# Inverse roots on ScalarE, row buffers for the first pass's results, and another order of VectorE's sums in a trunk layer on eight cores

### What does this kernel compute?

```python
def rms_norm(x, g):
    return x * rsqrt(mean(x * x, axis=-1) + 1e-6) * g

# per sequence: 16 meta tokens, then x of 2048 tokens x 2048 channels, fp32
u = rms_norm(h, g_pre_mix)
z_pool, v_conv, g_conv, gate_a, gate_b = split(u @ w_in)       # 1024, 1024, 1024, 2048, 2048 columns
y_a = causal_multiscale_pool(z_pool, w_pool_grp, pool_scale) @ w_pool_out
y_b = conformer_conv(v_conv, g_conv, w_dw, b_dw, ln_g, ln_b) @ w_conv_out   # holds a LayerNorm over channels
m = sigmoid(gate_a) * y_a + sigmoid(gate_b) * y_b
h = h + rms_norm(m @ w_o, g_post_mix)
u = rms_norm(h, g_pre_mlp)
f = square(relu(u @ w_up)) @ w_down                            # 2048 -> 8192 -> 2048
h = h + rms_norm(f, g_post_mlp)
return h without the meta tokens
```

### What does the change do?

Three things are changed. Every square root on ScalarE with a reciprocal on VectorE becomes a logarithm and an exponential with the factor -0.5, both on ScalarE. Pass 0's results are written into the buffer that held the row of h, one of seven (five before), and stored from there one chunk at a time; F is released by VectorE's sum and no longer by the store; the chunks come in another order, and are spread between the other work of a quad. Where neither holds, the weight differences of the next quad (w_sums) stand ahead of the sum C22 in VectorE's order. The remaining calls of `inverse` are each replaced by the wait on ScalarE, and the squares of h in the mixer of pass 1 are spaced otherwise (HQ_AT).

```diff
@@ -166,7 +166,7 @@
     hacc = [piece(8, "hacc0"), piece(9, "hacc1")]
     rowX = [piece(i, f"rowX{i}") for i in range(6)]
     rowC = [piece(2 + i, f"rowC{i}") for i in range(3)]
-    rowH = [piece(2 + i, f"rowH{i}") for i in range(3)] + [at_piece(G0 + 2048 * i, f"rowH{3 + i}") for i in range(2)]
+    rowH = [piece(i, f"rowH{i}") for i in (2, 3, 4, 8, 9)] + [at_piece(G0 + 2048 * i, f"rowH{10 + i}") for i in range(2)]
     qp = [piece(5, "qp0"), piece(10, "qp1")] + [at_piece(P0 + 8192 + 2048 * i, f"qp{2 + i}") for i in range(4)]
     st = [sb(G0 + 1024 * i, [128, 512], FP16, f"st{i}") for i in range(4)]
     facc = [piece(6, "facc0"), piece(7, "facc1")]
@@ -251,8 +251,14 @@
     def cols(s, h):
         return slice(s * TP + h * 512, s * TP + h * 512 + 512)
 
-    HQ_AT = [0, 0, 0, 0, 0, 1, 2, 4, 6, 6, 8, 9, 11, 13, 14, 14, 18, 18, 18, 19, 20, 22, 23, 24, 27, 28, 29, 30, 32]
+    HQ_AT = [0, 0, 0, 0, 1, 2, 4, 5, 6, 7, 9, 10, 12, 14, 15, 17, 18, 19, 20, 21, 23, 24, 25, 26, 27, 28, 29, 30, 32]
     LAST = NPASS - 1
+
+    def tail_chunk(r):
+
+        p, i = divmod(r, 4)
+        return [(1, 0), (1, 1), (0, 0), (0, 1)][i] if p == 0 else [(1, 2 * p + 1), (0, 2 * p), (1, 2 * p), (0, 2 * p + 1)][i]
+
     TAILS = [(0, 0, 512), (1, 0, 256), (1, 256, 256)]
 
     T = Counts()
@@ -270,13 +276,13 @@
         xs_in = [semaphore(f"xs_in{i}") for i in range(4)]
         rowX_in = [semaphore(f"rowX{i}") for i in range(6)]
         rowC_in = [semaphore(f"rowC{i}") for i in range(3)]
-        rowH_in = [semaphore(f"rowH{i}") for i in range(5)]
+        rowH_in = [semaphore(f"rowH{i}") for i in range(7)]
         rowU_in = [semaphore(f"rowU{i}") for i in range(4)]
         raw_in = {"H": semaphore("rawH_in"), "U": semaphore("rawU_in")}
         st_out = [semaphore(f"st_out{i}") for i in range(4)]
         u2_kept = semaphore("u2_kept")
         h_kept = [semaphore(f"h_kept{i}") for i in range(4)]
-        f_kept = [semaphore(f"f_kept{i}") for i in range(8)]
+        f_kept = [semaphore(f"f_kept{i}") for i in range(7)]
         out_kept = semaphore("out_kept")
         cst_in, meta_in, wgrp_in = (semaphore(n) for n in ("cst_in", "meta_in", "wgrp_in"))
         a_in = [semaphore(f"a_in{i}") for i in range(4)]
@@ -548,7 +554,7 @@
                         plain_out(n, o)
                         if n == 96 and o == 1:
                             e.wait_ge(dve_done, T.at("dve", "fs", 95, 3))
-                            for h in range(2):
+                            for h in (1, 0):
                                 ones_sum(("NF", 0, h), facc[h], "act", 6 + h)
                     return
                 raw, (s1, s2, s4) = raw_at[quad_raw(n)], quad_sums(n)
@@ -610,9 +616,12 @@
 
         def scalar(e):
             def root(step, dst, n=512, bias=eps[:, 0:1], scale=1.0 / D):
+
                 e.wait_ge(mm_done, T.at("mm", *step))
-                e.activation(out=dst, in_=bank_of(*step)[:, 0:n], func=AF.Sqrt, scale=scale,
-                             bias=bias).then_inc(act_done, T.up("act", *step))
+                e.activation(out=dst, in_=bank_of(*step)[:, 0:n], func=AF.Ln, scale=scale,
+                             bias=bias).then_inc(act_done, T.up("act", "ln", *step))
+                e.wait_ge(act_done, T.at("act", "ln", *step))
+                e.activation(out=dst, in_=dst, func=AF.Exp, scale=-0.5).then_inc(act_done, T.up("act", *step))
 
             e.wait_ge(dve_done, T.at("dve", "consts"))
             for h in range(2):
@@ -841,7 +853,7 @@
                 h, oc = GAP[name]
                 kind, s, q, t = quad(n)
                 if s == 1:
-                    e.wait_ge(f_kept[t], 32)
+                    e.wait_ge(dve_done, T.at("dve", "fin", h, 2 * t + oc))
                 elif n == NUP:
                     e.wait_ge(h_kept[3], 64)
                 e.activation(out=F[:, h, 2 * t + oc, :], in_=bk, func=AF.Copy).then_inc(act_done, T.up("act", *step))
@@ -917,6 +929,9 @@
                         act_done, T.up("act", "fl", g, oc))
                     e.activation(out=part, in_=part, func=AF.Copy, scale=gql[:, oc:oc + 1]).then_inc(
                         act_done, T.up("act", "fg", g, oc))
+                    if g == 1 and oc == 1:
+                        for i in (3, 4):
+                            e.wait_ge(f_kept[i], 16 * len(range(i, 32, 7)))
                     if g > 0 and oc == 1:
                         h0, d0, w0 = TAILS[g - 1]
                         root(("NL", g - 1), f_r[h0][:, d0:d0 + w0], w0, bias=eps[:, 3:4])
@@ -926,11 +941,6 @@
         def vector(e):
             def add(out, a, b, *step):
                 return e.tensor_tensor(out=out, in0=a, in1=b, op=ALU.add).then_inc(dve_done, T.up("dve", *step))
-
-            def inverse(r, *step):
-                e.wait_ge(act_done, T.at("act", *step))
-                e.reciprocal(out=r, in_=r).then_inc(dve_done, T.up("dve", "inv", *step))
-                e.wait_ge(dve_done, T.at("dve", "inv", *step))
 
             e.memset(ones_f, 1.0)
             e.memset(eps[:, 0:1], RMS_EPS)
@@ -1210,10 +1220,11 @@
                 h, oc = GAP[name]
                 return F[:, h, 2 * quad(n)[3] + oc, :]
 
-            def f_room(n, h):
+            def f_room(n, name):
                 kind, s, q, t = quad(n)
+                h, oc = GAP[name]
                 if kind == "dn" and s == 1 and q == 0:
-                    e.wait_ge(f_kept[t], 32)
+                    e.wait_ge(dve_done, T.at("dve", "fin", h, 2 * t + oc))
                 elif n == NUP:
                     e.wait_ge(h_kept[2 + h], 64)
 
@@ -1222,12 +1233,11 @@
 
             def combine(n, name, i, src, mm):
 
-                h = GAP[name][0]
                 r = qp[(4 * n + i) % 6]
                 e.wait_ge(act_done, T.at("act", "r%d" % (i + 1), n))
                 e.wait_ge(mm_done, T.at("mm", mm, n))
                 if n >= NUP:
-                    f_room(n, h)
+                    f_room(n, name)
                 add(r if n < NUP else f_part(n, name), r, banks[3 * (n % 2) + src], name, n)
                 T.value[("dve", "done", n, i)] = T.now.get("dve", 1)
 
...
@@ -991,12 +1001,12 @@
                 dve_done, T.up("dve", "mss"))
             for k in range(4):
                 raw_u(1, k)
-            inverse(i_r[0], "N1", 0, 0)
+            e.wait_ge(act_done, T.at("act", "N1", 0, 0))
             raw_evict("v", 0)
             raw_evict("g", 0)
             for k in range(4, 12):
...
@@ -1254,38 +1264,32 @@
                     e.wait_ge(dve_done, T.now["dve"])
                     add(facc[h], banks[6 + o % 2], facc[h], "fs", n, o)
 
-            def mlp_tail(p):
-
-                order = [(0, 2 * p), (1, 2 * p), (0, 2 * p + 1), (1, 2 * p + 1)]
-                for i in range(5):
-                    if i < 4:
-                        h, k = order[i]
-                        e.scalar_tensor_tensor(out=F[:, h, k, :], in0=F[:, h, k, :], scalar=gql[:, k:k + 1], in1=facc[h],
-                                               op0=ALU.mult, op1=ALU.mult).then_inc(dve_done, T.up("dve", "fr", h, k))
-                    if i > 0:
-                        h, k = order[i - 1]
-                        r = 4 * p + i - 1
-                        e.wait_ge(rowH_in[r % 5], 16 * (r // 5 + 1))
-                        e.wait_ge(dve_done, T.at("dve", "fr", h, k))
-                        add(F[:, h, k, :], F[:, h, k, :], rowH[r % 5], "fin", h, k)
+            def mlp_tail(r):
+
+                h, k = tail_chunk(r)
+                e.scalar_tensor_tensor(out=F[:, h, k, :], in0=F[:, h, k, :], scalar=gql[:, k:k + 1], in1=facc[h],
+                                       op0=ALU.mult, op1=ALU.mult).then_inc(dve_done, T.up("dve", "fr", h, k))
+                e.wait_ge(rowH_in[r % 7], 16 * (r // 7 + 1))
+                e.wait_ge(dve_done, T.at("dve", "fr", h, k))
+                add(rowH[r % 7], F[:, h, k, :], rowH[r % 7], "fin", h, k)
 
             def up_hook(i):
 
                 if i == 3:
-                    inverse(yacc[0], "NO", 1, 0)
+                    e.wait_ge(act_done, T.at("act", "NO", 1, 0))
                 if i == 12:
-                    inverse(yacc[1], "NO", 1, 1)
+                    e.wait_ge(act_done, T.at("act", "NO", 1, 1))
...
@@ -1452,8 +1456,7 @@
                 for half in range(2):
                     a_sum(n, 1, half)
                 if n == 96:
-                    for h in range(2):
-                        inverse(facc[h], "NF", 0, h)
+                    e.wait_ge(act_done, T.at("act", "NF", 0, 1))
                     mlp_tail(0)
                 evict(1)
                 for half in range(2):
@@ -1465,14 +1468,26 @@
                 w_sums(n + 1)
                 evict(3)
                 if n == 96:
-                    mlp_tail(1)
+                    e.wait_ge(act_done, T.at("act", "NF", 0, 0))
+                    for r in (1, 2, 3):
+                        mlp_tail(r)
 
             for n in range(NQ):
                 if is_plain(n):
```

(82 more changed lines are left out.)

### What does the profiler show before the change?

One profiled execution on the slowest core, in us unless ns is written; L12 is line 12 of the kernel. 1 busy time (PEld: TensorE's weight loads), 2 busy tenths in 40 slices (PEclk: granted clock), 3 DMA queues, 4 the chain that ended last, 5 costly groups with the idle time before them and its releaser, 6 DMA issues.

```text
span 3088.2 us, 41273 instructions; the slowest of 8 cores (3053.5 to 3088.2 us)
## 1 busy us (share of the span) xinstructions
PE 2929.8 (95%) x14244; PEld 1374.5 (45%) x14244; DVE 1519.8 (49%) x2174; ACT 1010.5 (33%) x1771; POOL 124.5 (4%) x239
## 2 busy tenths in 40 slices
PE   5999999999889999999999999999999997789996
PEld 2445544444344544444444444444444443334445
DVE  5622123645761123435676534333345677455648
ACT  2222343233323351035555555555311122111133
POOL 0000000000000000000000000000000000000000
PEclk8999999999999999999999999999999998899998
DMA  6656757668974646435897686666765676775674
GB/s 166 103 83 108 120 95 171 128 140 179 214 153 87 119 94 143 92 57 123 201 202 162 133 186 128 133 129 131 166 123 103 143 154 155 166 167 92 141 150 164
DMA packets 186906, 424.99 MB, mean 138 GB/s; under 512 B 19152, under 2 KB 113616, under 8 KB 156752
## 3 DMA queue, kind: packets, MB, share of 16 engines
q0 software_dynamic: 33840, 245.91, 46.6%
q1 hardware_dynamic: 116000, 142.88, 15.9%
q10 hardware_dynamic: 36864, 33.57, 3.2%
HBM read 588.47 MB, written 71.30 MB: 214 GB/s over the span
## 4 chain that ended last, share of the span: by engine, by line
PE 82%; DMA 6%; DVE 5%; SPq 3%; issue 3%; ACT 1%; ACTq 0%; DVEq 0%; POOLq 0%
PE pb L519 41%; PE pb L323 31%; PE pb L600 3%; PE pb L528 3%; DMA out<-f 2%; PE pb L372 2%; SPq L1565 1%; DMA rowX<-x 1%; DVE pt L928 1%; DMA u_keep<-u2s 1%; SPq L1573 1%; PE pb L335 1%; DMA f<-x 1%; DVE f L928 1%; DMA pB<-pBp 1%
## 5 line engine op out<-in xcount | busy, mean ns | idle before, releaser
L323 PE MATMUL pb<-u,slot 128*128 128x512 bf16 x4416 | 962.6, 380 | 16.1 <-ACT gsa L669 15.9
L323 PEld LDWEIGHTS pb<-u,slot 128*128 128x128 bf16 x4416 | 432.1, 98 | 536.1 <-issue 23.8
L519 PE MATMUL pb<-rawH,wslot 128*128 128x512 f16 x1952 | 449.8, 383 | 31.9 <-DVE wslot L1206 23.4
L807 ACT ACTIVATE qp<-pb 128x512 f32<-128x512 f32 x342 | 202.9, 593 | 641.6 <-PE pb L519 640.1
L519 PE MATMUL pb<-rawU,wslot 128*128 128x512 f16 x1696 | 384.2, 379 | 0.0
L928 DVE TENSOR_TENSOR qp<-qp,pb 128x512 f32<-128x512 f32 x192 | 131.7, 686 | 374.7 <-ACT qp L807 231.8
L519 PEld LDWEIGHTS pb<-rawH,wslot 128*128 128x128 f16 x1952 | 191.8, 99 | 269.8 <-issue 46.4
L519 PEld LDWEIGHTS pb<-rawU,wslot 128*128 128x128 f16 x1696 | 165.8, 98 | 200.3 <-issue 0.6
L817 ACT ACTIVATE qp<-qp 128x512 f32<-128x512 f32 x192 | 121.0, 630 | 214.7 <-DVE qp L928 186.1
L519 PE MATMUL pb<-S4a,wslot 128*128 128x512 f16 x656 | 159.7, 387 | 8.4 <-DVE f L928 7.1
L824 ACT ACTIVATE st<-qp 128x512 f16<-128x512 f32 x256 | 153.8, 621 | 24.7 <-DMA hid_keep<-st 7.5
(11 more groups left out here) (173 smaller groups left out, 2848.8 us busy)
## 6 DMA issues: line engine op xcount, KB each, us to landing
wslot<-w_up POOLq DMA_DIRECT2D x64, 1024.0 KB, 8.8
slot<-w_in POOLq DMA_DIRECT2D x56, 1024.0 KB, 13.1
wslot<-w_dn POOLq DMA_DIRECT2D x56, 1024.0 KB, 9.0
hid_keep<-st ACTq DMA_DIRECT2D x256, 128.0 KB, 5.8
slot<-w_cv POOLq DMA_DIRECT2D x18, 1024.0 KB, 10.2
slot<-w_o POOLq DMA_DIRECT2D x16, 1024.0 KB, 9.1
rowX<-x SPq DMA_DIRECT2D x64, 256.0 KB, 9.6
h_keep<-f SPq DMA_DIRECT2D x16, 1024.0 KB, 13.6
```

The costliest lines, as they stand in the source:

```text
L323: inst = e.matmul(bk, lhsT=w[:, k * n + c0:k * n + c0 + 128], rhs=rhs(k), start=(k == 0), stop=(k == nk - 1))
L519: inst = e.matmul(bk, lhsT=wslots[n % 3][:, blk, k, :], rhs=rhs[:, k, :], start=(start and k == 0), stop=(k == 7), skip_group_check=not start)
L807: e.activation(out=qp[at % 6], in_=banks[3 * (n % 2) + src], func=AF.Copy).then_inc(act_done, T.up("act", "r%d" % (i + 1), n))
```

### How long did it take before?

| | us |
|---|---|
| time, median of 3 runs | 3078.74 (3078.62 to 3081.15) |
| the profiled execution's own time | 3089.97 |
| its span, slowest of 8 cores | 3088.2 (cores 3053.5 to 3088.2) |
| TensorE busy | 2929.8 (95%) |
| VectorE busy | 1519.8 (49%) |
| ScalarE busy | 1010.5 (33%) |

### What was expected?

The prediction saw TensorE starved in the down projection's third quarter and expected almost TensorE's rate there. Terms of 55, 8 and 0 us summed to 63, rounded down to 60, giving 3018 us, range 2996 to 3043.

### Did it help?

New time over old: 0.9943, so faster.

The changed kernel took 3067.74 us, the median of 20 runs, against 3082.28 us for the kernel before, timed again beside it. The ratio is 0.9943, with a 95% interval of 0.992 to 0.9965: faster by about 18 us (11 to 25), and outside the forecast range of 2996 to 3043 us.

A forecast was written before the change was run, and what follows sets the result against it.

The forecast's parts named there:

- The step on quads 96 to 103: Third quarter of the down projection: F reusable once VectorE has read it, so nearly TensorE's rate; 55 us gained.
- the excess of 68.5 us: Eight quads from 2579.60 us take 166.9 us where eight normally take 98.4.
- what remains: Quad 96's first copy and the next still wait; 10 to 15 us of stall and slower clock estimated.
- the strongest way to the other side: Row buffer's store and reload exceed 21 us, early weight differences delay C22; ends near 3090 us; slower given 0.03.
- The step on the roots: Reciprocals of 3.35 us leave VectorE for an extra ScalarE pass of 0.7 us; 8 us gained.
- The wait for hacc at the head of pass 2: Part of the roots' term: this wait of 13.5 us may halve.
- Two table loads a root: Cost allowed on ScalarE for the new roots: perhaps two table loads of 1.28 us.
- The weight differences ahead of C22: They take 2.1 us from a VectorE wait for ScalarE: 0 gained, at worst a few us lost.
- Rounding down for other cores: The sum of 63 us was cut to 60 because other cores stalled less.

The follow-up runs named there:

- run 25: No run label: in "the run 25 us", 25 us is the gain of the changed kernel with every root put back, against the kernel before; ratio 0.9918.

### Why was the prediction wrong?

The direction was right, the size was not: 60 us were forecast, the slowest core got about 18 (0.9943 of 3082 us), and the time lies outside the range. Core by core, where the clock stays up, the gain is 34 us: from 3064.2 us (the kernel before, on one chip) to 3030.0 on average, and 34 and 33 us on the two chips on which both kernels were timed side by side. So the larger part of the miss, 26 us, is a gain that was sized too large, and the other 16 are a cost that the forecast did not have, a low granted clock. **The main cause is the stretch of quads 96 to 103**, which was to gain 55 us and gained 23, because the rows of h come back late through their buffers.

**The step on quads 96 to 103: 55 us forecast, 23 measured.** The wait that was to go did go. F was released by VectorE and not by the store, and TensorE's 21.1 us wait for the copy into F fell to 1.2, the 23.4 us behind the weight difference T4 to nothing. The row buffers and the new order, with every root as before, made a core 21.1 us faster and the run 25 us. Two numbers in the sum were wrong. First, the excess of 68.5 us was read off the slowest core of one execution; over the eight cores it was 57.5 (155.9 less 98.4). Second, 10 to 15 us were allowed for what remains, and 35 remained (133.1 less 98.4): on core 2, 25 us of waits and 12 of lower clock.

**The reason for what remained** is a path that the prediction named only as the strongest way to the other side: the round trip of a row buffer. It was set against 21 us for seven rows and given little chance. In the same stretch before the change, a row of h had landed in 6.8 us by median, and a store of twice the size in 7.6. In the changed kernel store and reload took 10.9 and 9.2 us by median, 20.1 us together, and up to 20.4 us for a single reload, so the ring runs at its limit and late transfers reach TensorE: VectorE waited 24.8 us for rows, TensorE 17.4 us for VectorE's sums. The order in which SyncE issues is a limit too, and the prediction did not look at it: each reload waits for a store to land with the next store behind it, and SyncE spent 65 of 114 us in that wait. VectorE's work, which the step counted instead (10.6 of 12.3 us a quad), isn't the limit. Nor is the number of bytes as such: with a 4 MB load left out of the stretch it took 127.0 us against 129.7. When those 4 MB were moved among the stores and reloads, VectorE's wait for rows rose to 43.4 us and the stretch to 142.6. That points to the way of the row buffers, whether for their number or for SyncE's order. No kernel with a larger ring, or with stores and reloads in separate queues, was made, so the two are not told apart, and how much either would return is not measured.

**The cost that was not in the sum: a low granted clock early on.** In the changed kernel, pairs of cores were granted 0.81 of TensorE's clock up to about 234 us, from 85 us on while TensorE was fully busy. Eight tiles took 17.61 us each in place of 14.62, 24 us in all. In its own executions 38 of 68 pairs had a low mean clock, with cores at 3055.6 us on average against 3030.0. A core's loss is some 25 us, but the metric is the slowest of eight, and in all but one of the 17 executions some pair pays (that one took 3047.4 us). On a chip where no pair had it, with the first three roots put back, three of four executions ended at 3042 to 3046 us, close to the top of the forecast range, and the gain was 29 us. The Trainium skill (TensorE: Matmul & The Clock Gate, Seeing it yourself) describes a peak-current limiter that takes a whole die to 13/16 of the clock and holds it while the load lasts. The level agrees with the 0.81 of this trace; here, though, cores 2 and 3 had it while 0 and 1 of the same die had 1.00, and it ended near 234 us under full load.

What brings it is shown in part only. It seems to depend on the chip: on one, the kernel before had it on 0 of 52 pairs, on another on 8 of 64. On that other chip the changed kernel had it on 18 of 32, the same with the first three roots put back on 8 of 28, and with the new functions but a spare reciprocal of 3.35 us holding the old timing on 8 of 24. That speaks against logarithm and exponential themselves, and for the earlier return of TensorE (16 to 18 us of work between 60 and 85 us, where the slower start has mostly 13 to 15). The profiled executions agree: with the early return all eight low pairs have the low clock from 73 or 74 us on, behind a return at 63 to 64 us; with the old timing none of three does, two have it from 45 us, before the first root, and one from 2646 to 2809 us. So a part of the low clocks comes from elsewhere. Where the kernel before had its own is not known, as none fell in a profiled execution. Why the two kernels of the old timing show more, 16 of 52 pairs, than its 8 of 64 stays open; with counts of this size it can be chance, and so can a part of the distance to 18 of 32.

**The step on the roots came out higher than forecast, and partly for another reason.** 8 us were forecast; the roots behind the first three brought 9.4 us on a core, and the first three, put alone into the kernel before, another 3; they were not priced by themselves. The wait for hacc at the head of pass 2 was expected to halve, and hardly moved: 11.4 us before and 10.1 after, mean of eight cores. A wait next to it, for ScalarE's gate values, fell from 13.4 to 9.7, and in the up projection TensorE was busy 296.8 us of 300 (1400 to 1700 us) with the new roots there, and 290.7 with all roots put back. Two table loads a root were allowed for and did not come: four loads at this line before, four after.

**The weight differences ahead of C22: 0 forecast, and no trace of more.** TensorE had no wait between 1700 and 2300 us in either kernel, and its waits for these differences between 1200 and 1700 us went from 0.7 to 1.1 us. This part was not tried alone.

**Rounding down for other cores is no allowance for a loss that strikes at random.** The prediction took off 3 us since other cores stalled less. In a time set by the slowest of eight, a loss of some 25 us on single pairs took 16 us off the gain.

### What carries over to other kernels?

Size a stall over all cores, not on the slowest one, and when buffers go round a ring, compare the ring's turn (store plus reload, under the load of that stretch) with the time in which the consumer goes round it; a ring at 20 of 21 us isn't covered. Read the issuing engine's order as well: where a reload waits for a store and the next store stands behind it, few stores are under way at a time. After a change, look at the granted clock by core and stretch, and not only at its mean, before explaining a difference by the program: here a restart some 3 us earlier in the start-up went with a loss of 24 us in the dense stage behind it on more of the cores. For a metric of the slowest core, count how many cores are hit, over many executions and on one and the same chip.

### What was not expected of the hardware?

TensorE's granted clock stood at 0.81 for about 150 us on two cores of a die while the other two ran the same instructions at 1.00. The pairs 0 and 1, 2 and 3 and so on went together in every profiled execution, and over all runs of the changed kernel and its variants the pairs' mean clocks form two groups (0.9795 and below, 0.981 and above). The same mean clock came from low stretches in three places, from 45, from 73 and from 2646 us on. The kernel before showed it on none of 52 pairs on one chip and on 3 of 44 and 8 of 64 on two others, and the changed kernel's median was 3061.7 us on one chip and 3077.3 on another, 16 us apart, so a comparison of two kernels across chips can mislead by nearly as much as the change is worth.
